# One program block for four, in a hybrid SSM and attention encoder layer on eight cores

### What does this kernel compute?

```
h    = rms_norm(x, norm_mix_pre)
proj = h @ w_in        -> z | x,B,C | dt | q latent | kv latent | rope key | gates
xbc  = silu(centred_depthwise_conv(xbc))          # 5 taps
y    = ssd(forward) + flip(ssd(backward)) + d_skip * x ; y = y * silu(z), grouped rms_norm
y_ssm = y @ w_ssm_out
q, k, v from the latents (rms_norm, w_q_b, w_kv_b), rotary parts, softmax attention, 16 heads
y_mla = attention @ w_mla_out
mixed = (sigmoid(g_a) * y_ssm + sigmoid(g_b) * y_mla) @ w_out
x = x + rms_norm(mixed) ; x = x + rms_norm(relu(rms_norm(x) @ w_up)**2 @ w_down)
```

### What does the change do?

The block is opened once, in `build`, and the four stages add their instructions to it. The drains and barriers between the stages go. Instead, the engines wait on semaphores of the stage before wherever they reuse its buffers or read what it made. The six small loads are issued by SyncE in the first stage, after the last x tile and ahead of the loads of weight tile 4 and later ones, and their buffers are allocated beside hT. In the attention stage the roles of the two wide PSUM pairs are exchanged for the latents, q, the values and the turned y.

```diff
 stage_norm
-        block = ctx.enter_context(nc.Block())
+        keep["hT_lo_done"], keep["kv_copied"] = lo_done, kv_copied
+        block = keep["block"]
 ...
             for p in range(4, TT):
                 load_x(p)
+            for small, at_row, width in keep["small_rows"].values():
+                sp.dma_start(small[:], ap["rows"][at_row:at_row + width].partition_broadcast(P)).then_inc(keep["small_in"], 16)
+            sp.dma_start(keep["positions"][:], ap["positions"]).then_inc(keep["small_in"], 16)
             for n in range(4, LAST + RAW):
                 w.load(sp, n)
 stage_ssd
-        block = ctx.enter_context(nc.Block())
+        block = keep["block"]
 ...
-            sp.dma_start(dtb_row[:], ...).then_inc(rows_in, 16)
...
 ...
             dve.wait_ge(rows_in, 96)
+            dve.wait_ge(keep["kv_copied"], TT + 1)
 ...
             pe.wait_ge(keep["consts"], 8)
+            pe.wait_ge(keep["hT_lo_done"], TT + 1)
 ...
+                if s == 0:
+                    pe.wait_ge(keep["kv_copied"], TT + 1)
 stage_attention
-        Q_BANKS = (ps_k[:], ps_s[0][:, 0:HALF], ps_s[0][:, HALF:SEQ])
+        Q_BANKS = (ps_k[:], ps_s[1][:, 0:HALF], ps_s[1][:, HALF:SEQ])
 -        V_BANKS = (ps_s[1][:, 0:HALF], ps_s[1][:, HALF:SEQ], ps_s[0][:, 0:HALF], ps_s[0][:, HALF:SEQ])
+        V_BANKS = (ps_s[0][:, 0:HALF], ps_s[0][:, HALF:SEQ], ps_s[1][:, 0:HALF], ps_s[1][:, HALF:SEQ])
-        Y_BANKS = (ps_k[:], ps_o[:], ps_s[1][:, 0:HALF], ps_s[1][:, HALF:SEQ])
+        Y_BANKS = (ps_k[:], ps_o[:], ps_s[0][:, 0:HALF], ps_s[0][:, HALF:SEQ])
 ...
             sp.wait_ge(keep["y_out"], 16 * GROUPS)
+            sp.wait_ge(w.used, T_QB)
             sp.dma_start(y, ap["y"]).then_inc(y_in, 16)
 ...
+            act.wait_ge(keep["gate_sum"], GATE_QUARTERS)
             nc.scalar.activation(last_quarter, last_quarter, ACT.Sigmoid).then_inc(gate_done, 1)
 ...
+            act.wait_ge(keep["y_out"], 16 * GROUPS)
             for i in range(2 * TT):
 ...
+            dve.wait_ge(keep["y_sq"], GROUPS)
             nc.vector.tensor_scalar(y_stat[:], ...)
 ...
+            pe.wait_ge(keep["lat_done"], 4)
+            pe.wait_ge(keep["y_diag"], GROUPS)
             for k in range(2):
                 last = pe.transpose(ps_o[:, k * P:(k + 1) * P], qlat[:, k * P:(k + 1) * P], ident[:])
 ...
+                if n == 0:
+                    pe.wait_ge(keep["tok_done"], UNITS)
+                    pe.wait_ge(keep["seg_exp"], GROUPS)
+                    pe.wait_ge(keep["gate_sum"], GATE_QUARTERS - 1)
+                elif n == 1:
+                    pe.wait_ge(keep["gate_sum"], GATE_QUARTERS)
+                else:
+                    pe.wait_ge(keep["off_done"], GROUPS)
 ...
             pe.wait_ge(lat_lo, 1)
+            pe.wait_ge(keep["left_done"], 2 * GROUPS)
 ...
-                pe.wait_ge(v_lo, 2 * TT - 5 + q + 1)
+                pe.wait_ge(v_lo, 2 * TT - 4 + q - 1)
                 turn_y(q)
 ...
             keys(0, 0)
+            pe.wait_ge(v_lo, 2 * TT)
             keys(0, 1)
 stage_tail
+            sp.wait_ge(keep["gated"], 1)
+            sp.wait_ge(keep["q_turned"], PAIRS)
+            sp.wait_ge(w.used, T_MLA)
             sp.dma_start(x[:], ap["x"][0:P, :]).then_inc(x_in, 16)
 ...
             pool.wait_ge(x_in, 16)
+            pool.wait_ge(keep["pv_mm"], PAIRS)
 ...
+                        if left is attT and h == 0:
+                            pe.wait_ge(keep["att_lo"], 2 * i + 2)
 build
+        keep["block"] = ctx.enter_context(nc.Block())
```

More of the change, by code:

```diff
@@ L424, in stage_ssd @@
         cum_exp = sb("cum_exp", [P, 2 * HEADS])
-        dtb_row, alog_row = sb("dtb_row", [P, 2 * HEADS]), sb("alog_row", [P, 2 * HEADS])
-        a_exp = alog_row
-        kvn_row, qn_row, freq_row = sb("kvn_row", [P, KVR]), sb("qn_row", [P, QR]), sb("freq_row", [P, RH])
+        dtb_row, alog_row, freq_row, kvn_row, qn_row = (keep["small_rows"][n][0] for n in ("dtb", "alog", "freq", "kvn", "qn"))
+        a_exp, pos = alog_row, keep["positions"]
         rows = [sb(f"group_rows{s}", [P, 2, GW]) for s in range(2)]
         y_part, y_skip, y_sum, y_off = sb("y_part", [P, GW]), sb("y_skip", [P, GW]), sb("y_sum", [P, GW]), sb("y_off", [P, 2, GW])
-        pos = sb("positions", [P, TT], I32)
         pos_f = sb("positions_f", [P, TT])
@@ L448, in stage_ssd @@
         after = x_diag[:].rearrange("p a b -> p (a b)").rearrange("p (t h) -> p t h", t=TT)
-        rows_in, group_in, gate_in = sem("ssd_rows_in"), [sem(f"group_rows_in{s}") for s in range(2)], sem("gate_bias_in")
+        rows_in, group_in, gate_in = keep["small_in"], [sem(f"group_rows_in{s}") for s in range(2)], sem("gate_bias_in")
         pad_in, pad_done, conv_done, feat_done = sem("pad_in"), sem("pad_done"), sem("conv_done"), sem("feat_done")
@@ L463, in stage_ssd @@
         dve_step, conv_step, act_step, lat_done = sem("ssd_dve_steps"), sem("conv_steps"), sem("ssd_act_steps"), keep["lat_done"]
-        block = ctx.enter_context(nc.Block())
+        keep |= {"gate_sum": gate_sum, "y_diag": y_diag, "off_done": off_done, "tok_done": tok_done, "seg_exp": seg_exp,
+                 "left_done": left_done, "y_sq": y_sq}
+        block = keep["block"]
         SLOTS = UNITS + DRAIN + 2
@@ L504, in _ @@
         def _(sp):
[L505 to L510, removed]
             for n in range(T_SLOT + SLOT_COUNT[0] + RAW, T_V + RAW - 1):
@@ L1569, in _ @@
             last.then_inc(lat_turned, 1)
-            for n, (to, cs) in enumerate(((ps_s[0], slice(0, P)), (ps_s[1], slice(P, 2 * P)), (ps_pt, slice(AT_DT - QK, AT_DT)))):
+            for n, (to, cs) in enumerate(((ps_s[1], slice(0, P)), (ps_s[0], slice(P, 2 * P)), (ps_pt, slice(AT_DT - QK, AT_DT)))):
+                if n == 0:
[6 more added lines that the diff above has]
+                    pe.wait_ge(keep["off_done"], GROUPS)
                 for p in range(TT):
@@ L1967, in build @@
                 keep["hT"] = [sb(f"hT_{n}", [P, KT, HC], F32R, hidden) for n in ("hi", "lo")]
+                keep["small_rows"] = {n: (sb(f"{n}_row", [P, width], scope=hidden), at_row, width) for n, at_row, width in (
+                    ("dtb", R_DTB, 2 * HEADS), ("alog", R_ALOG, 2 * HEADS), ("freq", R_FREQ, RH), ("kvn", R_KVN, KVR), ("qn", R_QN, QR))}
+                keep["positions"], keep["small_in"] = sb("positions", [P, TT], I32, hidden), sem("small_rows_in")
                 stage_norm(nc, ap, keep, sem)
```

6 lines of the change are left out of this document (3 added, 3 removed).

### What did one profiled run look like?

How to read it: one execution, slowest core, us unless ns; L and a number is a source line. 1 busy time by engine, 2 the same in 40 slices (tenths; PEclk the granted TensorE clock), 3 DMA queues, 4 the chain that set the end, 5 groups by cost and what they waited for, 6 DMA issues and landing times. The chain is left out here.

```text
span 794.8 us, 10286 instructions; the slowest of 8 cores (786.5 to 794.8 us)
## 1 busy us (share of the span) xinstructions
PE 741.8 (93%) x3824; PEld 617.3 (78%) x3824; DVE 611.5 (77%) x781; ACT 423.0 (53%) x616; POOL 196.7 (25%) x272
## 2 busy tenths in 40 slices
PE   2999999999999999999999998999799998699997
PEld 2997778888888888888888865787577776478885
DVE  3743998788698786987768777587788776889886
ACT  5554245734534335343353464676476664678874
POOL 1001021607134171351713584200121121000000
PEclk9999999999999999999999999899999999999999
DMA  8705113121221212223122156629223317759990
GB/s 246 234 15 175 70 53 106 54 89 62 71 66 53 100 61 74 72 106 120 54 69 64 54 179 201 210 79 309 89 80 133 131 56 252 250 186 336 340 327 29
DMA packets 29586, 104.42 MB, mean 131 GB/s; under 512 B 3936, under 2 KB 4320, under 8 KB 29408
## 3 DMA queue, kind: packets, MB, share of 16 engines
q1 hardware_dynamic: 28512, 100.61, 38.3%
q0 software_dynamic: 1024, 3.15, 1.3%
HBM read 102.17 MB, written 1.57 MB: 131 GB/s over the span
## 5 line engine op out<-in xcount | busy, mean ns | idle before, releaser
L197 DVE TENSOR_TENSOR w_lo<-w_raw,w_hi 128x1024 fp32r<-128x1024 f32 x116 | 151.0, 1334 | 58.2 <-ACT w_hi L193 57.5
L207 PE MATMUL proj<-hT_hi,w_hi 128*128 128x512 f32 x384 | 154.9, 403 | 2.8 <-DVE w_lo L197 1.7
L208 PE MATMUL proj<-hT_lo,w_hi 128*128 128x512 f32 x384 | 151.7, 395 | 0.0
L209 PE MATMUL proj<-hT_hi,w_lo 128*128 128x512 f32 x384 | 150.9, 393 | 0.0
L193 ACT ACTIVATE w_hi<-w_raw 128x1024 fp32r<-128x1024 f32 x116 | 118.6, 1056 | 52.9 <-PE proj L209 32.8
L747 DVE SCALAR_TENSOR_TENSOR conv_sum<-conv_in,vec,conv_sum 128x1024 f32<-128x1024 f32 x96 | 129.4, 1348 | 3.4
L207 PEld LDWEIGHTS proj<-hT_hi,w_hi 128*128 128x128 f32 x384 | 72.2, 188 | 19.6 <-DVE w_lo L197 2.0
L209 PEld LDWEIGHTS proj<-hT_hi,w_lo 128*128 128x128 f32 x384 | 72.2, 188 | 16.6
L208 PEld LDWEIGHTS proj<-hT_lo,w_hi 128*128 128x128 f32 x384 | 72.3, 188 | 15.4
L532 POOL TENSOR_TENSOR conv_in<-conv_in,vec 128x14 f32<-128x14 f32 x48 | 12.3, 256 | 239.5 <-ACT conv_in L639 239.5
L690 ACT ACTIVATE conv_sum<-conv_sum 128x1024 f32<-128x1024 f32 x24 | 25.5, 1062 | 82.0 <-DVE conv_sum L747 82.0
(11 more groups left out here) (378 smaller groups left out, 1768.6 us busy)
## 6 DMA issues: line engine op xcount, KB each, us to landing
w_raw<-in_stream SPq DMA_DIRECT2D x124, 512.0 KB, 4.8
w_raw_ahead<-in_stream SPq DMA_DIRECT2D x49, 512.0 KB, 8.1
n_x<-in_x SPq DMA_DIRECT2D x8, 512.0 KB, 9.6
group_rows<-in_rows POOLq DMA_DIRECT2D x8, 256.0 KB, 4.1
scratch_y<-y_off POOLq DMA_DIRECT2D x8, 128.0 KB, 2.7
probs<-scratch_y SPq DMA_DIRECT2D x1, 1024.0 KB, 7.7
tail_post_row<-in_rows SPq DMA_DIRECT2D x2, 512.0 KB, 11.8
n_row<-in_rows SPq DMA_DIRECT2D x1, 512.0 KB, 6.6
```

The costliest lines, as they stand in the source:

```text
L197: self.nc.vector.tensor_tensor(self.lo_of(n)[:], self.raw_of(n)[:], self.hi_of(n)[:].bitcast(F32), ALU.subtract).then_inc(self.lo_done, 1)
L207: pe.matmul(out, a[0], b[0], start=start, stop=False)
L208: pe.matmul(out, a[0], b[1], start=False, stop=False)
L209: return pe.matmul(out, a[1], b[0], start=False, stop=stop)
```

### How fast was the old version?

| | |
|---|---|
| median of 3 runs | 798.99 us (797.44 to 800.54) |
| the profiled execution | 796.67 us |
| its span on the slowest core (core 5) | 794.8 us |
| spans of the eight cores | 786.5 to 794.8 us |
| TensorE busy | 741.8 us, 93% |
| VectorE / ScalarE / GpSimd busy | 611.5 / 423.0 / 196.7 us |
| mean granted TensorE clock, core 5 | 0.987 |

### Did it help?

The edit saved 1.3% of the run time.

The changed kernel takes 788.19 us, the median of 4 runs (787.01 to 790.73), and the kernel before took 799.12 us beside it (4 runs, 797.44 to 800.54). The ratio is 0.9868 with a 95% interval of 0.9837 to 0.9900. On the chip of the last set of experiments the changed kernel ran again: 0.9850 (0.9834 to 0.9867). So the change is worth 10.5 us by the first ratio and 12.0 us by the second; the two medians differ by 10.9. Some executions of these kernels run 15 us or more longer, with a lower clock on the cores of one die, and the ratios and medians from here on leave them out.

A forecast was written before the change was run, and what follows sets the result against it. TensorE was taken as the bound through most of the span, with gains only at the three boundaries: 4.1 + 3.4 + 1.1 = 8.6 us, plus 1.4 us of clock, 10.0 us off 798.99 us gives 789.0 us; range 785.0 to 794.0.

The forecast's parts named there:

- rival 3: All boundaries: the change does not remove the drains, only the small loads come early; 2.9 us gained, 796.1 us; chance 0.05.
- rival 4: Long stretch, 100 to 450 us: TensorE is granted a lower clock; 804 us with 27 us of it; chance 0.04.
- signs of being wrong: TensorE idle time falling by less than 7 us, x-tile waits before 50 us, or same-size waits between 505 and 560 us.
- The sign with the x tiles: First stage: the forecast is wrong if TensorE waits for x tiles in the first 50 us.
- First boundary, 4.1 us: Norm to SSM: barrier 1.2 us, two low-part waits 1.7 us and the la_by_column wait 1.2 us all go.
- The third, 1.2 us named la_by_column: Norm to SSM: TensorE's wait for GpSimd's la_by_column hangs on VectorE's chain and goes when that starts 9.6 us earlier.
- The early loads cost nothing: First stage: some 0.85 MB of added loads taken to cost nothing; bounds 0 and 3.7 us if x tiles are held up.
- Second boundary, 3.4 + 1.4 us: SSM to attention: TensorE's gap, held by GpSimd's drain, goes for 3.4 us; 1.4 us of clock comes back.
- counting only half of the clock: Second boundary: core 5 loses 2.9 us to the low clock; only about half, 1.4 us, is taken into the sum.
- Rival 1: Second boundary: weights behind the reload of y arrive no earlier, so nothing gained; 5.2 us in all, 793.8 us; chance 0.12.
- Third boundary, 1.1 us: Attention to tail: ScalarE's next weight tile and TensorE's wait move 1.1 us earlier; bounds -1.1 and 3.3 us.
- rival 2: Third boundary: GpSimd's two tail operations fall on two weight tiles, not one; -1.1 us there, 791.2 us; chance 0.06.

The follow-up runs named there:

- run 15: Not a run label: the words belong to "run 15 us or more longer", a duration by which some executions exceed the others.
- e10: The changed kernel run again with no edit, on the chip of the last set of experiments; ratio 0.9850 to the kernel before.
- e12: The changed kernel with the first barrier put back and the small rows loaded at their old place behind it; ratio 0.9927.
- e5: The changed kernel with the second barrier put back and the last group's store of y issued by ScalarE instead of GpSimd; ratio 0.9903.
- e2: The changed kernel with the barrier between the state-space and attention stages put back; ratio 0.9941.
- e4: The changed kernel, still one block, with the small rows' loads put back at their old place in SyncE's list; ratio 0.9896.
- e8: The changed kernel with the reload of y issued by GpSimd instead of SyncE; ratio 0.9873.
- e6: The changed kernel, no barrier, with the last group's store of y issued by ScalarE instead of GpSimd; ratio 0.9876.
- e3: The changed kernel with the barrier between the attention stage and the tail put back; ratio 0.9877.
- e7: The changed kernel with GpSimd's second wide tail product made once, small, at program start and read back broadcast; ratio 0.9857.
- e11: The edit of e7 on the changed kernel, with GpSimd's remaining tail product no longer waiting for a row it doesn't read; 786.81 us, ratio 0.9856.

### Why the prediction came out as it did

**The time.** 789.0 us was forecast and 788.2 measured; the sum of 10.0 us stands against 10.5 or 12.0. The barriers did go (against rival 3), and the long stretch kept its clock (against rival 4): step B is 431.5 us on all eight cores after the change, to 0.1 us. But the terms are not all right, and that their sum comes so near is partly luck: misses of 1 to 2 us in both directions cancel.

One of the prediction's own signs of being wrong did appear. TensorE's idle time, the span less its busy time, was to fall by 7 us or more. It falls from 51.1 to 46.5 us in the mean of the eight cores, and to 45.6 in e10: by 4.6 or 5.5 us. The terms below say where the rest is: 1.2 us of a wait that stays, 0.5 us or more in the SSM output product, 0.9 us in the tail. And part of what was won was a slow clock, which is busy time and not idle time. The sign with the x tiles could decide nothing, as TensorE waits 13.1 us for them up to 56 us before the change already, and 13.7 (12.9 in e10) after it.

**First boundary, 4.1 us: the sum right by luck, one term wrong.** The barrier's 1.2 us and the two waits for `w_lo` (1.7 on core 5, 1.45 in the mean) went as said. The third, 1.2 us named la_by_column, did not: all eight cores of the changed kernel still wait 1.2 us ahead of the segments, now for ScalarE's copy of `turned`. The step that failed is "I count all three as gone". The row named the one of several semaphores that came last; behind it stood another that came at nearly the same time. On five of before's eight cores the row already bears ScalarE's name, so one more core would have shown it. That copy starts as soon as TensorE's own transposes end, so no earlier chain of VectorE can move it. In its place came a term that the prediction did not have. Each core's B of before, less 431.5 us and its own waits for `w_lo`, leaves 0.4 to 0.5 us on the three cores whose clock stayed up and 1.6 to 2.9 us on the five where it fell, 1.4 us in the mean of eight. Core 5, which the prediction read, is one of the three; there the boundary gave 3.4 us, 1.2 of the barrier and 2.2 in step B. The early loads cost nothing that A shows, as taken: 40.9 us against 42.2, 1.2 of it the barrier. (Core 7 of the profiled execution after the change waits 2.4 us for x tiles in A, and core 6 waits 3.3 us; in e10 only one core waits, 1.6 us, and e12 with neither rows nor group rows early has waits up to 1.1 us on four.)

**Second boundary, 3.4 + 1.4 us: right in mechanism, perhaps small in size.** GpSimd's drain held it (e5). Step C went from 3.5 to 0.2 us, and with it all of the clock's loss behind it: D falls by 0.7 us in the mean of the eight cores, and by 2.5 us on core 5, where the prediction had 2.9. Putting the barrier back costs 5.8 or 7.3 us (e2), above the 4.8 of the sum, with interval ends some 2 us to either side. The reason given for counting only half of the clock, that the slowest core will be one on which the clock falls somewhere else, is borne out. Core 7, the slowest after the change, has a mean clock of 0.986 over its span, as core 5 had 0.987, with falls where the change does nothing:

```profile
560.00:580.00 20.00, 17.15 (x83) 14.10 (x83) 13.79 (x24) 11.77 (x23) 3.37 (x3) 0.83 0.05 13
680.00:700.00 20.00, 15.18 (x55) 11.82 (x54) 15.08 (x22) 13.98 (x23) 0.00 (x0) 0.74 0.52 173
```

The Trainium skill, "TensorE: Matmul & The Clock Gate", section "Part 1: The HAM clock gate", has idleness lead to the low rate; by that rule, the traces agree in the direction: at this boundary gaps of 3 us had falls behind them on some cores, 1.6 us (e5) and none had no falls. But in the kernel before, core 6 had a gap of 3.5 us and no fall, and core 7 one of 2.1 us and a fall, and at the first boundary core 4 of e4 fell to 0.91 over a stretch with a single wait of 0.6 us, so the gap's length alone doesn't decide it.

**Rival 1 in small.** Of the 3.3 us, 0.5 (E against before) to 1.1 us (against e2) is lost again in the SSM output product. It is not the order of issue: taking the reload out of the queue of the weight loads (e8) or starting it 1 us sooner (e6) changed nothing. That the reload and the weight loads share the DMA engines' rate, the rival's other half, is left open by these runs.

**Third boundary, 1.1 us.** G falls by 1.2 us on five cores and 2.2 on three. Then H takes 0.9 us more, so 0.3 or so is left. This is the term mis-sized: GpSimd's two products lie on the three low parts of the first tail weight tiles on seven cores in place of four (rival 2 happened, in part). On core 7 that costs VectorE 3.3 us; TensorE's waits for these parts grow from 2.0 to 2.9 us in the mean, go back to 2.0 with the barrier (e3), and fall to 1.0 with the second product gone (e7). The Trainium skill, "SBUF — State Buffer", section "SBUF: two separate sides", has the port pair that VectorE and GpSimd share locked for the whole of the instruction that starts first, on VectorE's side for operations with two inputs in SBUF. By that rule, the trace of e11 agrees row by row: beside GpSimd's product the two operations that read PSUM take 0.69 and 0.68 us, and the one with both inputs in SBUF takes 1.23 us, where it took 0.69 us at 654.45, ahead of the product. The low part at 655.06 began 0.23 us ahead of GpSimd's product and kept its 1.22 us; the product then took 3.23 us, where core 1 of e11 has 2.38 us for it.

### What carries over to other kernels?

A barrier between stages costs its own microsecond, and the slowest drain ahead of it: here GpSimd's 4.3 to 5.7 us set it, and with that gone VectorE's 1.17. Look at each engine's last instruction, and keep stores off an engine whose drain waits for their landing. Read the same boundary on all cores before pricing it; the slowest of eight can be one where a gap took the clock down, and two delays of one boundary can cost more together than apart. A wait's named releaser is only the last to come, so ask which other semaphore stands just behind it.

### What did the runs show that I had not expected?

- GpSimd's drain at the end of a block lasts until its own store has landed (5.60 us; 1.29 us with no store of its own), while ScalarE's takes 0.11 us right behind a store that lands 4.8 us after issue.
- The first barrier and the late rows cost 4.5 us together and 2.8 us one by one on the traces, and brought the clock down on five cores of eight, which neither did on more than one.
- A stretch of 2.2 us taken out of the tail in the median of the cores (e7, e11) did not show in the time.
